# Layer norm inside the gate section, convolution output tiles between the filter, spectrum and transform steps

## What was changed

Convolution taps are counted through all sections (TAPS_IN and 4 or 7 in a unit), so that they end before the third group of gate units. The layer norm's mean, squares, root, scaling and SiLU stand in the gate section; GpSimd's scaling and split of that result go to VectorE. The first two filter products stand in the gate section too. The eight output units of the convolution branch are put between the filter, spectrum, transform and inverse steps; each result is multiplied by its gate, and six of the eight are written back over the gate's place in DRAM and read again later. The last stage then has the eight hyena units alone. Buffers and PSUM banks are moved to make room. The core of the diff:

```diff
+        CONV_ORDER = (2, 3, 4, 5, 6, 7, 0, 1)
+        CONV_BANK = (4, 6, 6, 0, 2, 6, 6, 4)
+        U_BANK = (4, 6, 4, 6, 4, 4, 6, 4)
+        GIN_USES = (2 * KC - 1, 2 * KC - 1, KC, KC)
+        TAPS_IN = {(0, 0, 2): 4, (0, 0, 3): 4, (0, 1, 0): 4, (0, 1, 1): 4, (0, 1, 2): 6, (0, 1, 3): 6}
+        def taps_in_unit(s, i, j):
+            return TAPS_IN.get((s, i, j), 4 if s == 1 else 7 if s == 2 else 0)
+        def taps_until(u):
+            return min(KC * TAPS, sum(taps_in_unit(*v) for v in UNITS[:UNITS.index(u)]))
+        MEAN_AFTER, SQUARES_AFTER, SCALE_AFTER = (2, 2, 1), (2, 2, 3), (2, 3, 0)
+        assert taps_until((2, 2, 0)) == KC * TAPS
...
+            for c in range(2):
+                sp.wait_ge(g_stored[c], 16 * KD)
+                load_conv_gate(c)
+            sp.wait_ge(eo_sum, 1)
+            sp.wait_ge(abs_ready, 2)
+            for n, table in enumerate((cosine, sine)):
+                for o in range(2):
+                    sp.dma_start(BACK_RAW[n][:, o * HN:(o + 1) * HN, :],
+                                 table.rearrange("(t p o) n -> o p t n", o=2, p=P)[o, :, :, 0:H]).then_inc(table_in, 16)
+            for c in range(KD):
+                if c < KD - 2:
+                    sp.wait_ge(m_free, c + 1)
+                    sp.dma_start(gate_dram[CONV_ORDER[c], :, :],
+                                 GIN[c % 2][:].rearrange("p s n -> p (s n)")).then_inc(g_stored[c % 2], 16)
+                if c == 0:
                     sp.wait_ge(taps_ready, LT)
-                else:
-                    sp.wait_ge(ub_lo, KC)
-                sp.dma_start(X0[:], x0_dram[:, :, s * L:(s + 1) * L].rearrange("k p n -> p k n")).then_inc(x0_in, 16)
-            sp.wait_ge(k_ready, LT)
-            sp.wait_ge(u_mm, 2 * LT)
+                    sp.dma_start(SKIP[:], hy_skip.to_broadcast([P, DC])).then_inc(skip_in, 16)
+                if c < KD - 2:
+                    sp.wait_ge(g_stored[c % 2], 16 * (KD + c // 2 + 1))
+                    load_conv_gate(c + 2)
+                if c == 3:
+                    sp.wait_ge(k_ready, 2 * LT)
+                if c in (3, 5):
+                    s = (c - 3) // 2
+                    ge(sp, ub_lo, s * KC)
+                    sp.dma_start(X0[:], x0_dram[:, :, s * L:(s + 1) * L].rearrange("k p n -> p k n")).then_inc(x0_in, 16)
+                if c >= 3 and c - 3 < 4:
+                    load_out(KD + c - 3)
...
+            pool.wait_ge(conv_done, KC)
+            pool.wait_ge(tile_sum, 2)
+            nc.gpsimd.tensor_tensor(CSUM[:], CSUM[:], CONV[:, 3, :, :], ALU.add).then_inc(tile_sum, 1)
...
-                        pool.wait_ge(ln_root, 2)
-                        pool.wait_ge(ln_sq, f + 1)
-                        nc.gpsimd.tensor_tensor(CONV[:, f, :, :], CONV[:, f, :, :], LNRS[:], ALU.mult).then_inc(ln_x, 1)
-                    else:
-                        pool.wait_ge(at_hi, f + 1)
-                        nc.gpsimd.tensor_tensor(AT[1][:, f, :, :], CONV[:, f, :, :], AT[0][:, f, :, :].bitcast(F32),
-                                                ALU.subtract).then_inc(at_lo, 1)
...
+                if (s, i, j) == MEAN_AFTER:
+                    act.wait_ge(x0_stored, 16 * KC)
+                    for ct in range(KC):
+                        act.wait_ge(ln_x, ct + 1)
+                        nc.scalar.activation(LNSQ[ct][:], CONV[:, ct, :, :], ACT.Square).then_inc(ln_sq, 1)
+                if (s, i, j) == SQUARES_AFTER:
+                    act.wait_ge(ln_mm, 2)
+                    act.wait_ge(ones_set, 4)
+                    nc.scalar.activation(LNRS[:], PS[:, 4:6, :], ACT.Sqrt, bias=EPS[:, 1:2]).then_inc(ln_root, 1)
+                if (s, i, j) == SCALE_AFTER:
+                    for ct in range(KC):
+                        act.wait_ge(ln_x, KC + ct + 1)
+                        steps.then(nc.scalar.activation(CONV[:, ct, :, :], CONV[:, ct, :, :], ACT.Silu,
+                                                        bias=col("ln_b", ct), scale=col("ln_g", ct)))
+                        high(AT[0][:, ct, :, :], CONV[:, ct, :, :], at_hi)
+                if s == 2 and i == SECTIONS[2][0] - 1 and 0 < j < 3:
+                    act.wait_ge(w_used, used_count((s, i, j - 1)))
+                    split_out(2 * j - 2)
+                    split_out(2 * j - 1)
...
-                if s == 1:
-                    dve.wait_ge(a_ready, KC)
-                    conv_taps(i, range(4 * j, 4 * j + 4))
-                if s == 2:
-                    conv_taps(i, range(12 + 5 * j, min(12 + 5 * j + 5, TAPS)))
+                conv_taps(taps_until((s, i, j)), min(KC * TAPS, taps_until((s, i, j)) + taps_in_unit(s, i, j)))
+                q = 4 * i + j - 4 * (SECTIONS[2][0] - 1)
+                if (s, i, j) == MEAN_AFTER:
+                    dve.wait_ge(ln_mm, 1)
+                    for ct in range(KC):
+                        V.tensor_tensor(CONV[:, ct, :, :], CONV[:, ct, :, :], PS[:, 0:2, :], ALU.subtract).then_inc(ln_x, 1)
+                if (s, i, j) == (2, 2, 2):
+                    for half in range(2):
+                        dve.wait_ge(ln_sq, 2 * half + 2)
+                        steps.did(V.tensor_tensor(LNSQ[2 * half][:], LNSQ[2 * half][:], LNSQ[2 * half + 1][:], ALU.add))
+                    steps.wait()
+                    V.tensor_tensor(LNSQ[0][:], LNSQ[0][:], LNSQ[2][:], ALU.add).then_inc(square_sum, 1)
+                if (s, i, j) == SCALE_AFTER:
+                    dve.wait_ge(ln_root, 1)
+                    V.reciprocal(LNRS[:], LNRS[:]).then_inc(ln_root, 1)
+                    dve.wait_ge(ln_root, 2)
+                    for ct in range(KC):
+                        V.tensor_tensor(CONV[:, ct, :, :], CONV[:, ct, :, :], LNRS[:], ALU.mult).then_inc(ln_x, 1)
+                if s == 2 and q == 1:
+                    for n in range(2):
+                        split_out(n)
+                    for ct in range(KC):
+                        dve.wait_ge(at_hi, ct + 1)
+                        low(AT[1][:, ct, :, :], CONV[:, ct, :, :], AT[0][:, ct, :, :], at_lo)
+                if s == 2 and q == 2:
+                    dve.wait_ge(taps_in, 32)
+                    dve.wait_ge(decay_in, 32)
+                    taps_times_decay(0)
+                    for n in range(2, 4):
+                        split_out(n)
+                if s == 2 and q == 3:
+                    taps_times_decay(1)
...
+            def conv_gated(c):
+                bank, place = CONV_BANK[c], GIN[c % 2]
+                dve.wait_ge(w_used, NU + c + 1)
+                dve.wait_ge(gin_in[c % 2], 16 * (c // 2 + 1))
+                V.scalar_tensor_tensor(place[:], PS[:, bank:bank + 2, :], col("conv_b", CONV_ORDER[c]), place[:],
+                                       ALU.add, ALU.mult).then_inc(m_free, 1)
...
+            fold(0)
+            taps_times_decay(2)
+            taps_times_decay(3)
+            even_odd(0, 0)
+            even_odd(0, 1)
+            dve.wait_ge(eo_sum, 4)
+            for n, (table, total) in enumerate(((PLUS, PLUS_SUM), (MINUS, MINUS_SUM))):
+                dve.wait_ge(table_hi, n + 1)
+                low(table[1][:], total[:], table[0][:], table_lo)
+            fold(1)
+            conv_gated(0)
+            even_odd(1, 0)
+            even_odd(1, 1)
+            split_out(4)
+            conv_gated(1)
             for part in range(2):
                 eo_low(HN - 1, part)
+            split_out(5)
+            conv_gated(2)
+            split_out(6)
...
+            dve.wait_ge(back_sum, 2)
+            products(0, 0)
+            conv_gated(4)
+            products(0, 1)
+            products(0, 2)
+            split_out(KD)
+            products(0, 3)
             products(1, 0)
+            conv_gated(5)
+            split_out(KD + 1)
             products(1, 1)
             hyena_out(0)
             products(1, 2)
+            hyena_low(0)
             products(1, 3)
-            for n in range(4):
-                split_out(n)
             hyena_out(1)
+            hyena_low(1)
+            conv_gated(6)
+            conv_gated(7)
+            split_out(KD + 2)
+            split_out(KD + 3)
...
-                for q in range(2):
-                    n = 2 * dt + q
-                    j = n % 4
-                    dve.wait_ge(w_used, NU + n + 1)
-                    dve.wait_ge(gin_in[j], 16 * (n // 4 + 1))
-                    V.scalar_tensor_tensor(GIN[j][:], PS[:, 2 * j:2 * j + 2, :], col(("conv_b", "hy_b")[q], dt), GIN[j][:],
-                                           ALU.add, ALU.mult).then_inc(m_free, 1)
-                j = 2 * dt % 4
-                dve.wait_ge(m_free, 2 * dt + 2)
-                V.tensor_tensor(GIN[j][:], GIN[j][:], GIN[j + 1][:], ALU.add).then_inc(m_val, 1)
-                for n in (2 * dt + 4, 2 * dt + 5):
-                    if n < 2 * KD:
-                        split_out(n)
+                mixed, gated, bank = GIN[dt % 2], GIN[2 + dt % 2], 2 * (dt % 4)
```

(242 more changed lines are left out.)

237 lines of the change are left out of this document (86 added, 151 removed).

## What the kernel has to compute

```python
z = jnp.einsum('bld,dc->blc', rmsnorm(x, norm1_g), w_in) + b_in
a_in, hy_in, g_in = jnp.split(z, [2 * CONV_WIDTH, 2 * CONV_WIDTH + 3 * HYENA_WIDTH], axis=-1)
a = a_in[..., :CONV_WIDTH] * jax.nn.sigmoid(a_in[..., CONV_WIDTH:])
a = depthwise_conv(a, conv_dw_w, conv_dw_b)              # 31 taps
a = jax.nn.silu(layernorm(a, conv_ln_g, conv_ln_b))
y_a = a @ conv_w_out + conv_b_out
u = depthwise_conv(hy_in, hy_short_w, hy_short_b)        # 3 taps
x0, x1, v = jnp.split(u, 3, axis=-1)
k_fft = hyena_filter_spectrum(L, ...)                    # small MLP, decay, 1-norm, rfft
v = x1 * v
v = long_conv(v, k_fft) + hy_skip * v
y_b = (x0 * v) @ hy_w_out + hy_b_out
g_a, g_b = jnp.split(jax.nn.sigmoid(g_in), 2, axis=-1)
x = x + (g_a * y_a + g_b * y_b) @ w_o
x = x + expert_choice_moe(rmsnorm(x, norm2_g), router_w, exp_w_gate, exp_w_up, exp_w_down)
```

## Where the time went without the edit

| what | before |
|---|---|
| median of 3 runs | 1584.16 us (1583.8 to 1588.2) |
| the profiled execution's own time | 1584.08 us |
| its span in the trace | 1582.2 us |
| PE (TensorE matmuls) busy | 1483.1 us, 94% |
| DVE (VectorE) busy | 1193.5 us, 75% |
| ACT (ScalarE) busy | 812.6 us, 51% |
| POOL (GpSimd) busy | 192.4 us, 12% |
| mean DMA rate | 236 GB/s |

### Profiler output for the unedited kernel

The page is one execution under the profiler, slowest core; times in us unless marked ns, Lnnn a source line. Parts: engine busy times, 40 slices in busy tenths (PEclk is TensorE's granted clock), DMA queues, the critical chain, the costliest instruction groups (busy, mean ns, idle before and its releaser), DMA issues. The chain is left out here.

```text
span 1582.2 us, 18617 instructions
## 1 busy us (share of the span) xinstructions
PE 1483.1 (94%) x6908; PEld 1232.8 (78%) x6908; DVE 1193.5 (75%) x987; ACT 812.6 (51%) x758; POOL 192.4 (12%) x130
## 2 busy tenths in 40 slices
PE   7999999999988689999289999999999999999994
PEld 6788888888657578878278888888888888888884
DVE  5337888668778855432769888888888888888897
ACT  5313332211233312232257777777777777777775
POOL 1000000000124600001101011111012211011110
PEclk9999999999989899999699999999999999999997
DMA  7111223323200134463899999999999999999996
GB/s 222 54 41 51 56 53 113 106 81 107 74 27 1 54 133 134 142 222 143 302 346 356 376 375 377 376 375 375 383 375 377 375 375 382 377 378 375 375 364 231
DMA packets 218441, 373.29 MB, mean 236 GB/s; under 512 B 8315, under 2 KB 87227, under 8 KB 218396
## 3 DMA queue, kind: packets, MB, share of 16 engines
q1 hardware_dynamic: 211164, 346.45, 61.9%
q0 software_dynamic: 7232, 26.22, 5.5%
HBM read 341.18 MB, written 31.46 MB: 236 GB/s over the span
## 5 line engine op out<-in xcount | busy, mean ns | idle before, releaser
L1061 DVE TENSOR_TENSOR expert_lo<-expert_raw,expert_hi 128x2048 fp32r<-128x2048 f32 (+1 forms) x288 | 604.2, 2112 | 94.5 <-ACT expert_hi L728 93.4
L728 ACT ACTIVATE expert_hi<-expert_raw 128x2048 fp32r<-128x2048 f32 (+1 forms) x288 | 511.2, 1777 | 183.2 <-PE ps L1509 179.5
L1507 PE MATMUL ps<-expert_hi,slot_tokens_T_hi 128*128 128x512 f32 (+1 forms) x768 | 290.9, 379 | 4.7 <-DVE slot_tokens_T_lo L1061 2.4
L1509 PE MATMUL ps<-expert_hi,slot_tokens_T_lo 128*128 128x512 f32 (+1 forms) x768 | 286.0, 372 | 0.0
L1508 PE MATMUL ps<-expert_lo,slot_tokens_T_hi 128*128 128x512 f32 (+1 forms) x768 | 286.0, 372 | 0.0
L1507 PE MATMUL ps<-hT_hi,w_hi 128*128 128x512 f32 x576 | 226.0, 392 | 0.7 <-DVE hT_lo L1073 0.7
L1509 PE MATMUL ps<-hT_hi,w_lo 128*128 128x512 f32 x576 | 224.5, 390 | 0.0
L1508 PE MATMUL ps<-hT_lo,w_hi 128*128 128x512 f32 x576 | 224.4, 390 | 0.0
L1507 PEld LDWEIGHTS ps<-expert_hi,slot_tokens_T_hi 128*128 128x128 f32 x768 | 144.6, 188 | 28.2 <-issue 3.8
L1509 PEld LDWEIGHTS ps<-expert_hi,slot_tokens_T_lo 128*128 128x128 f32 x768 | 144.6, 188 | 20.5
L1508 PEld LDWEIGHTS ps<-expert_lo,slot_tokens_T_hi 128*128 128x128 f32 x768 | 144.8, 189 | 19.1
(11 more groups left out here) (265 smaller groups left out, 1904.3 us busy)
## 6 DMA issues: line engine op xcount, KB each, us to landing
expert_raw<-in_w_gate SPq DMA_DIRECT2D x64, 1024.0 KB, 8.9
expert_raw<-in_w_up SPq DMA_DIRECT2D x64, 1024.0 KB, 9.9
expert_raw<-in_w_down SPq DMA_DIRECT2D x64, 1024.0 KB, 8.1
expert_raw<-in_w_gate SPq DMA_DIRECT2D x32, 768.0 KB, 7.2
expert_raw<-in_w_up SPq DMA_DIRECT2D x32, 768.0 KB, 7.0
expert_raw<-in_w_down SPq DMA_DIRECT2D x32, 768.0 KB, 8.6
w_raw<-in_w_in SPq DMA_DIRECT2D x36, 512.0 KB, 4.7
gate_spill<-gate_stage SPq DMA_DIRECT2D x16, 512.0 KB, 3.1
```

The source lines that it names most:

```text
L728: nc.scalar.activation(out, src, ACT.Copy, **scale).then_inc(s, 1)
L1061: V.tensor_tensor(out, src, high_part.bitcast(F32), ALU.subtract).then_inc(s, 1)
L1507: nc.tensor.matmul(out, a[0], b[0], start=first, stop=False)
L1509: return nc.tensor.matmul(out, a[1], b[0], start=False, stop=last)
```

## A guess before measuring

In the rewritten 228 us stretch TensorE was not taken as the limit, except in output tiles; the expert phase was PE's. Stage terms summed to 191 us, 37 less, with 3 given back: 1550 us, range 1539 to 1565.

## Measured

Change in run time: -1.7%.

The changed kernel takes 1558.89 us (median of 4 runs, 1557.96 to 1559.73) against 1585.39 us for the kernel before beside it, a ratio of 0.9832 with a 95% interval of 0.9816 to 0.9847: 26.5 us less. The forecast was 34 us less, from 1584.16 to 1550 us: 37 gained, 3 given back.

What follows compares the result with a forecast made beforehand.

Steps and rivals of the forecast that it cites:

- 37 gained, 3 given back: Rewritten stretch, gate section's end to last output tile: 191 us against 228, 37 less; 3 us returned for unseen waits.
- TensorE is not the limit in the rewritten stretch: From 420.0 to 647.9 us, 228 us, PE has gaps; only the output tiles run at its pace, 5.44 us each.
- The sign that was given for the transform step: Transform step: VectorE's sums take 4.51 us beside GpSimd's layer-norm work; one PE wait for VectorE costs 11.4 us.
- The layer norm fits into the gate section: Gate section: seven taps take 9.2 us in a 10.9 us unit, layer norm done before 420 us; small matmuls add 7.6 us.
- The sum by stage: New stretch: 7.6 us in gate section, filter step 39, spectrum and transforms 98, hyena units 44 plus 2; together 191 us.
- The 2 us: Eight hyena units: 2 us added to their 44 us for gate loads that come twice as often.
- I give 3 back for waits I can't see: Whole estimate: 3 us of the 37 us gain returned for unseen waits.
- Behind the stretch the gain reaches the end, as the expert phase is PE's: Expert phase after the stretch: bound by PE, so the gain carries through to a 1550 us kernel.
- The gate loads as the price of the last stage: Last stage, eight hyena units: gate loads come twice as often and cost 2 us beyond 44 us.
- The way to a slower kernel: 16 gate units slip 2 us each and hyena units wait about 3 us each for gates: some 56 us, 1606 us.
- Its second half: Last stage, slower case: each hyena unit waits about 3 us for its gates from DRAM.
- The chances: faster 0.95, same 0.02: Whole kernel: probability 0.95 of faster, 0.02 of same, 0.03 of slower.

## Looking back

### Why the prediction was right, and where one term was too small

The main cause. The changed kernel is 26.5 us faster (ratio 0.9832, 0.9816 to 0.9847) because the stretch from the end of the gate section before (419.8 us) to the w_o product shrank from 227.9 to 191.8 us. Two things did it, and a run with only the first separates them. With the layer norm (and the taps and two filter products that make room for it) in the gate section, but the convolution units left together behind the transforms, the kernel took 1569.35 us, a ratio of 0.9894 and so about 17 us less than before. Putting those units between the steps gave the other 10.5 us (uncertain by some 2 us, as the kernel before itself moved by 2.5 us between the two sets of runs). Most of the first part is probably that GpSimd lost its layer-norm work: left out of the kernel before by itself, that work gave 16.5 us. This is not shown in the new order of steps. Of the 36.1 us in the stretch, 22 are waits of PE that went, and 14 are busy time that went: eight small matmuls fewer, some 3.6 us, and for the rest a mean granted clock of 0.97 in place of 0.91.

The forecast of 1550 us, with a range of 1539 to 1565, holds the measured 1558.89 us. Its steps fared differently.

- *TensorE is not the limit in the rewritten stretch.* Right: PE stood idle for 32.1 of the 227.9 us. The sign that was given for the transform step was misread, though. It was that VectorE's two small sums (one adds, one subtracts) took 4.51 us beside GpSimd's layer-norm work. The sums were held up, here from 506.46 to 510.97 us. But in four of the six steps where this happened ScalarE, which takes the sum next, had not waited for it. GpSimd's timeline of the kernel before:

```profile
507.57 2.85 POOL L652 TENSOR_TENSOR conv_sum<-conv_sum,ln_rstd 128x1024 f32<-128x1024 f32 x1
```

  This scaling of a convolution tile ended at 510.42 us, and VectorE 0.55 us behind it. ScalarE's timeline of the kernel before:

```profile
504.38 0.61 ACT L728 ACTIVATE y_re_hi<-spectrum_sum 128x512 fp32r<-128x512 f32 x1
...
510.45 1.25 ACT L893 ACTIVATE conv_sum<-conv_sum,small_params 128x1024 f32<-128x1024 f32 x1 [4.94 <-POOL conv_sum L652]
511.73 1.06 ACT L728 ACTIVATE conv_out_hi<-conv_sum 128x1024 fp32r<-128x1024 f32 x1
512.69 0.61 ACT L728 ACTIVATE y_re_hi<-spectrum_sum 128x512 fp32r<-128x512 f32 x1
```

  ScalarE waited 4.94 us for GpSimd's scaling, and then took the next sum's high part at 512.69 us without waiting for it; the sum had been ready for 1.7 us. So what set the pace here was a loop of ScalarE and GpSimd: high part, low part on GpSimd, scaling on GpSimd, SiLU on ScalarE, next high part, every 8.3 us. With only GpSimd's eight layer-norm operations left out of the kernel before, these high parts came 3.8 us apart, the way from the first to the sixth of them fell from 37.0 to 26.0 us, PE's wait before the second inverse transform fell from 11.4 to 3.4 us, and the kernel took 1571.48 us, 16.5 us less than before beside it. The Trainium skill, page "SBUF — State Buffer", section "SBUF: two separate sides", says that a VectorE operation with two SBUF inputs and a GpSimd operation that reads SBUF share a port pair under an exclusive lock, held for the whole instruction. By that rule VectorE ends just after GpSimd does, and the trace agrees with its 0.55 us.

- *The layer norm fits into the gate section.* Right. Seven taps took 9.20 us inside a unit of 10.9 us, and the gate section grew by 7.4 us against 7.6 us forecast. PE's idle time up to its end stayed as it was (10.2 us before, 10.3 us after), so the growth is the added small matmuls.

- *The sum by stage.* The filter step with four units took 40.5 us (39 forecast), spectrum and transforms with the other four 97.9 us (98), the hyena units on PE 46.0 us (44 plus 2 for gate loads). The w_o product began 36.1 us earlier, where 37 were forecast. The 2 us came out by luck: PE lost them waiting for weight splits (1.3 us for an output weight, 0.7 us for the first of w_o), not for gates.

- *"I give 3 back for waits I can't see."* This is the term that was too small: it came to about 10 us. The first part of the w_o product took 8.0 us longer than before, 6.2 us of it PE waiting for VectorE's gating. The rest, about 1.6 us between 36.1 - 8.0 = 28.1 us and the 26.5 us measured, lies behind it.

- *Behind the stretch the gain reaches the end, as the expert phase is PE's.* Right: the first expert matmul starts 26.2 us earlier (767.8 against 794.0 us), and the profiled span ends 26.0 us earlier.

- *The gate loads as the price of the last stage.* Wrong in its reason. VectorE waited for no gate load there. It waited for its weight splits, 17.7 us in the four of them, and three of these splits waited for weight loads that SyncE issues only when a mixed tile is done. Since VectorE writes the low part of the next mixed tile behind that split, each of these tiles waited for a load that the tile ahead of it had set off: they came up to 11.66 us apart, PE's units 5.44 us. With the four weight loads issued ahead of these waits, and all gate loads kept, the four splits waited 6.6 us, tiles came at most 5.93 us apart, PE's wait was gone, and the kernel took 1549.97 us, a ratio of 0.9769 (0.9748 to 0.979).

- *The way to a slower kernel* (gate units slipping by 2 us each, and 3 us of waiting for the gates in each hyena unit) did not come about. Its second half came near: tiles did come late, for another reason.

- *The chances: faster 0.95, same 0.02.* Too sure. If a change of under 2% counts as the same, the measured 1.7% does. The forecast itself lay only 2.2% below 1584.16 us, and the part of its range above 1552.5 us was under 2%.

What stays open: how the rest of GpSimd's 16.5 us, beyond the 11 us gained by the sixth high part, divides between held-up sums on VectorE, the products that stand behind them, and delayed low parts on GpSimd. ScalarE did wait for one held-up sum later on, 2.12 us before 527.55 us.

### What to carry to other kernels

Before giving GpSimd spare elementwise work, see what VectorE and ScalarE do beside it, and which of them is waited for: here leaving out eight such operations gave 16.5 us, most of it because ScalarE stood waiting for them in its program order. A stretched operation is not yet a cause; look whether the engine that needs its result waited for it. When output tiles are moved into waits, and a stage is left with half its tiles, look again at the order of its loads: a load issued behind a wait for a finished tile, and whose use stands in program order ahead of finishing the next one, makes a ring that can run no faster than the load's latency and the work behind it. Such a ring shows as a steady gap, longer than the tile's work, that ends each time with a DMA (here 8.99 and 11.66 us between tiles, against 5.44 us of PE's work).

### What was not expected of the hardware

Right behind the gate section the granted clock fell, with one short wait of PE before it. The changed kernel from the end of the gate section to the end of the filter step (columns as in the table by stage; the granted clock is the third number from the end):

```profile
427.20:430.10 2.90, 2.02 (x6) 0.70 (x5) 2.04 (x4) 2.69 (x4) 0.00 (x0) 1.00 0.08 32
430.10:437.30 7.20, 7.20 (x14) 4.06 (x15) 7.17 (x9) 3.06 (x3) 0.00 (x0) 0.54 1.02 323
437.30:467.70 30.40, 28.08 (x113) 20.13 (x111) 20.11 (x23) 9.33 (x12) 4.75 (x2) 1.00 0.48 154
```

For 7.2 us the clock was 0.54, close to the lower of its two levels (1.2 of 2.4 GHz), and then full again, while PE was busy for all of the 7.2 us. Ahead of the fall PE did four small filter products at full clock and waited 0.9 us for VectorE; why the clock fell there is not shown. Over the whole filter step the clock was 0.92 where the kernel before had 0.80, and in the spectrum and transform steps 0.98 against 0.90. The clock is part of the gain: the sixteen matmuls of the filter's 1-norm took 592 ns each in place of 784 ns.
